# Four conditioning pieces of layer 1, regrouped: two behind each feed-forward stage of layer 0

## The diff under test

The pieces `ada1_0` and `ada1_1` are both streamed and computed in the norm of `hidden00`, `ada1_2` and `ada1_3` in that of `hidden01`; `out00` and `out01` have none. The first two are turned and biased in the norm of `out01`, the other two at the start of `project1`. The number of blocks, their sizes and the arithmetic on them stay.

```diff
-ADA_IN_NORM = ["out00", "hidden00", "out01", "hidden01"]
+ADA_IN_NORM = {"hidden00": (0, 1), "hidden01": (2, 3)}
+ADA_TURNED = {"out01": (0, 1)}
...
-           ("out00", "ab_out", 8), ("ada1_0", "ada1", KD, 0), ("hidden00", "ffn0", 0), ("ada1_1", "ada1", KD, KD),
-           ("out01", "ab_out", 8), ("ada1_2", "ada1", KD, 2 * KD), ("hidden01", "ffn0", 0), ("ada1_3", "ada1", KD, 3 * KD),
+           ("out00", "ab_out", 8), ("hidden00", "ffn0", 0), ("ada1_0", "ada1", KD, 0), ("ada1_1", "ada1", KD, KD),
+           ("out01", "ab_out", 8), ("hidden01", "ffn0", 0), ("ada1_2", "ada1", KD, 2 * KD), ("ada1_3", "ada1", KD, 3 * KD),
...
                 if l == 1:
+                    ada_turn(1, 2)
                     ada_turn(1, 3)
...
-                piece = ADA_IN_NORM.index(name) if name in ADA_IN_NORM else None
...
-                if piece:
-                    ada_turn(1, piece - 1)
+                for n in ADA_TURNED.get(name, ()):
+                    ada_turn(1, n)
...
-                if piece is not None:
-                    ada_in_norm(piece)
+                for n in ADA_IN_NORM.get(name, ()):
+                    ada_in_norm(n)
...
-                if name in ADA_IN_NORM:
-                    n = ADA_IN_NORM.index(name)
+                for n in ADA_IN_NORM.get(name, ()):
                     keep_ada(1, n, first_block(f"ada1_{n}") + KD)
...
                 if l == 1:
+                    biased(1, 2)
                     biased(1, 3)
...
-                if name in ADA_IN_NORM[1:]:
-                    biased(1, ADA_IN_NORM.index(name) - 1)
+                for n in ADA_TURNED.get(name, ()):
+                    biased(1, n)
```

## What the kernel has to compute

```python
for l in range(DEPTH):
    mod = (silu(c) @ ada_w[l] + ada_b[l])[:, None, :]
    mod_c = (silu(c_ctx) @ ada_w[l] + ada_b[l])[None, None, :]
    sh1, sc1, g1, sh2, sc2, g2 = split(mod, 6)        # and the same of mod_c
    h, hc = x * (1.0 + sc1) + sh1, xc * (1.0 + csc1) + csh1
    y, yc = mixer(h, hc, ...)                         # ends in the output product
    x = layer_norm(ALPHA * x + g1 * y, ln1_g, ln1_b)
    x = layer_norm(ALPHA * x + g2 * swiglu(x * (1.0 + sc2) + sh2, ...), ln2_g, ln2_b)
    ...                                               # in layer 0 the context tokens too
```

## Where the time went without the edit

| what | value |
|---|---|
| median of 3 runs | 3855.55 us |
| profiled execution | 3852.96 us |
| its span | 3851.1 us |
| TensorE busy | 3505.1 us (91%) |
| VectorE busy | 2161.2 us (56%) |
| ScalarE busy | 1226.0 us (32%) |
| chain that ended last, TensorE's share | 85% |
| HBM read | 510.37 MB, 133 GB/s over the span |

### One profiled run, no edit

The page is one execution under the profiler, slowest core; times in us unless marked ns, Lnnn a source line. Parts: engine busy times, 40 slices in busy tenths (PEclk is TensorE's granted clock), DMA queues, the critical chain, the costliest instruction groups (busy, mean ns, idle before and its releaser), DMA issues.

```text
span 3851.1 us, 59762 instructions
## 1 busy us (share of the span) xinstructions
PE 3505.1 (91%) x21992; PEld 3056.0 (79%) x21992; DVE 2161.2 (56%) x3899; ACT 1226.0 (32%) x1840; POOL 93.5 (2%) x135
## 2 busy tenths in 40 slices
PE   7998998999889996679999999998758999999998
PEld 3567988967689765579999989986658899899997
DVE  2444545543455223866666666664396666666665
ACT  1223424421244212013444144443201444324444
POOL 0200000000000000200000000000020000000000
PEclk9999999999999987858999599999885899959999
DMA  7304545552145321203555045543120355504553
GB/s 268 135 10 172 185 169 186 185 197 88 44 148 185 127 77 44 88 0 118 187 185 186 21 158 185 186 160 120 60 77 0 136 185 186 188 2 174 186 187 128
DMA packets 140460, 512.94 MB, mean 133 GB/s; under 512 B 15904, under 2 KB 15904, under 8 KB 139584
## 3 DMA queue, kind: packets, MB, share of 16 engines
q1 hardware_dynamic: 139712, 507.48, 37.6%
q0 software_dynamic: 640, 4.00, 0.3%
HBM read 510.37 MB, written 1.05 MB: 133 GB/s over the span
## 4 chain that ended last, share of the span: by engine, by line
PE 85%; DVE 9%; ACT 2%; issue 1%; DMA 1%; PEld 1%; DVEq 0%; ACTq 0%; POOL 0%; PEldq 0%; SPq 0%; POOLq 0%
PE ps L878 29%; PE ps L936 22%; PE ps L1119 10%; PE ps L869 4%; PE ps L755 4%; PE ps L713 3%; PE ps L758 1%; PE ps L850 1%; PE ps L822 1%; PE ps L838 1%; PE ps L1081 1%; PE ps L907 1%; PE ps L901 1%; DVE arena L1530 1%; PE ps L718 1%
## 5 line engine op out<-in xcount | busy, mean ns | idle before, releaser
L1728 DVE TENSOR_TENSOR w_split<-ring,w_split 128x1024 fp32r<-128x1024 f32 x710 | 869.3, 1226 | 689.5 <-ACT w_split L1405 666.2
L878 PEld LDWEIGHTS ps<-x_split,w_split 128*128 128x128 f32 x9312 | 1170.5, 194 | 72.9 <-issue 48.0
L878 PE MATMUL ps<-x_split,w_split 128*128 128x256 f32 x9312 | 1179.7, 285 | 46.1 <-DVE w_split L1728 46.1
L1405 ACT ACTIVATE w_split<-ring 128x1024 fp32r<-128x1024 f32 x710 | 751.0, 1060 | 1126.8 <-PE ps L878 677.3
L936 PE MATMUL ps<-w_split,h_split 128*128 128x512 f32 x3864 | 934.3, 391 | 0.0
L936 PEld LDWEIGHTS ps<-w_split,h_split 128*128 128x128 f32 x3864 | 706.0, 188 | 133.7
L1119 PE MATMUL ps<-arena 128*128 128x64 bf16 x3072 | 373.6, 302 | 16.3 <-DVE arena L2019 16.3
L1119 PEld LDWEIGHTS ps<-arena 128*128 128x128 bf16 x3072 | 372.7, 146 | 17.6 <-issue 17.6
L1436 ACT ACTIVATE arena<-ps 128x512 f32 x128 | 77.1, 602 | 328.2 <-PE ps L1119 328.2
L1749 DVE TENSOR_TENSOR x<-x,arena 128x256 f32<-128x256 f32 x256 | 158.3, 618 | 16.6 <-ACT x L1411 16.6
L869 PE MATMUL ps<-arena,ring 128*128 128x256 f32 (+1 forms) x672 | 150.1, 386 | 9.2 <-DVEq L1524 7.1
(11 more groups left out here) (258 smaller groups left out, 2423.6 us busy)
## 6 DMA issues: line engine op xcount, KB each, us to landing
ring<-in_peer_u SPq DMA_DIRECT2D x256, 512.0 KB, 3.2
ring<-in_peer_v SPq DMA_DIRECT2D x256, 512.0 KB, 3.2
ring<-in_ffn_in SPq DMA_DIRECT2D x132, 512.0 KB, 3.2
ring<-in_ada SPq DMA_DIRECT2D x96, 512.0 KB, 4.5
ring<-in_ffn_out SPq DMA_DIRECT2D x66, 512.0 KB, 3.2
ring<-in_pq SPq DMA_DIRECT2D x32, 512.0 KB, 3.2
ring<-in_ml_in SPq DMA_DIRECT2D x26, 512.0 KB, 3.2
ring<-in_cd_in SPq DMA_DIRECT2D x22, 512.0 KB, 3.4
```

What stands on the lines that cost most here:

```text
L878: last = mm(dst, w_split[:, w, wp, at:at + P], rhs[rp], start=(first and i == 0), stop=(final and i == 2), skip_group_check=shared)
L1405: f(w_split[:, w, 0, :], ring[:, slot, :], ACT.Copy).then_inc(w_high, 1)
L1728: v.tensor_tensor(w_split[:, w, 1, :], ring[:, slot, :], w_split[:, w, 0, :].bitcast(F32), ALU.subtract).then_inc(w_low, 1)
```

## Expected

TensorE was taken to bound the kernel, but to wait for weights where the change acts. Blocks 20.5 us plus turns 1.0 us less 0.8 us returned gave 20.7 us more: 3876 us, range 3869 to 3882 us.

## Measured

Slower: a run takes 0.63% more time than it did.

The changed kernel takes 3880.24 us (median of 4 runs, 3879.34 to 3883.91), beside 3856.24 us of the kernel before in the same comparison: ratio 1.0063, 95% interval 1.0051 to 1.0076, or 24.0 us more. The forecast was 3876 us, range 3869 to 3882 us.

What follows compares the result with a forecast made beforehand.

Steps and rivals of the forecast that it cites:

- The wait for the ring: Ends of layer 0's feed-forward stages: TensorE already waits for weights; the ring holds six of a piece's eight blocks.
- 1.28 us a block, 10.2 us a place: Both feed-forward ends: 0.64 us waiting plus 0.64 us matmul per block; eight blocks cost 10.2 us, twice 20.5 us.
- 1.0 us of turns: Opening of layer 1's projection: two turns instead of one add about 1.0 us.
- Nothing to gain behind the output products: Behind layer 0's output products: removed work was hidden; only the opening 144 matmuls shorten, 0.4 us at each of two places.
- the sum: Whole kernel: 20.5 us of blocks plus 1.0 of turns less 0.8 returned, 20.7 us slower.
- a lower clock: Whole kernel, no place given: a clock starting lower was one way to the range's high end, 3882 us.
- The other side: Norm's tail and modulation hide the extra blocks; time stays about 3855 us; chance of within 0.2% was 0.04.

Runs made afterwards that it cites:

- second trace: The changed kernel run once more with no edit, for its trace: 3878.92 us, ratio 1.0049 to the kernel before.
- second half of the change alone: Against the changed kernel, pieces 0 and 1 put back as before; pieces 2 and 3 stay behind the second feed-forward stage: 3871.41 us, ratio 1.0037.
- first half of the change alone: Against the changed kernel, pieces 2 and 3 put back as before; pieces 0 and 1 stay behind the first feed-forward stage: 3867.27 us, ratio 1.0030.

## Looking back

### Why the prediction was right

**The main cause.** The two pieces that moved were free where they were and are paid for where they went. The two places are the ends of layer 0's feed-forward stages, first that of the context tokens, then that of the latent ones. Sixteen blocks of 512 KB, eight at each place, are now fetched while TensorE waits for them, and the next stage cannot begin before the last of them is copied. In a pair of executions that were equal to 0.04 us up to the first moved piece, the changed kernel's span was 23.7 us longer, and 20.3 us of that lie between the first output norm and layer 1's feed-forward norm: 7.6 us at the first place (10.05 us until the output product starts, less 2.5 us by its clock), 13.1 us at the second, and 0.4 us back elsewhere. With the transfers of two of the four pieces left out, eight blocks at each place, and their matmuls, copies and turns kept, the two places were 13.4 us shorter; the kernel took 3859.86 us instead of 3880.24 us, of which some 7 us lie elsewhere. So most of the added time is the wait for transfers. The rest is TensorE's: back to back, without transfers, the matmuls of eight blocks take 4.83 us at the first place and 3.64 us at the second, and there the next product still starts 4.5 and 4.0 us later than before the change.

**The wait for the ring (held).** The prediction said that TensorE already stood waiting for transfers at the end of both feed-forward stages, since the ring holds six blocks and a piece has eight, and that every further block would cost a whole transfer. The changed kernel's trace has ten paced blocks at each place, where there were two, and the step between them is 1.28 us whether a block's matmuls take 0.64 us or, at the low clock, 1.08 us. (By the code a slot is fetched again once the block six places earlier has been used, not five as the description of the kernel has it; six is what the argument needs.)

**1.28 us a block, 10.2 us a place (held at the first, too small at the second).** The price of a block was read from conditioning blocks near the start of the span, and eight blocks at each place make 10.2 us. At the first place the output product started 10.05 us later in the equal pair, 9.9 us in the other. At the second, the projection of layer 1 started 12.5 us later in the equal pair, against the forecast 10.2 us of blocks and 1.0 us of turns. The turn cost 0.85 us more (1.85 against 1.00 us); one block among the ten came 2.1 to 2.5 us after the one ahead of it instead of 1.28 us, in all three traces with sixteen whole blocks at that place. In the first trace of the changed kernel it is the block at 817.83 us, 2.11 us after the one at 815.72 us. In each of the three traces a transfer of 0.02 MB of the program's own instructions falls at about the start of the block ahead of the late one: in the microsecond from 815 us here, from 813 us in the second trace (late block at 815.97 us), from 806 us with the second half of the change alone (late block at 808.69 us). The view of the transfers from 815 to 816 us (queue, packets, MB, share of the 16 transfer engines):

```profile
q8 instruction: 1, 0.02, 6.4%
```

With three quarters of the matmuls of two pieces left out, this transfer lies between 805 and 808 us, ahead of the conditioning blocks, and no block is late. That it delays the block fits these four traces; no run tested it.

**Nothing to gain behind the output products (held).** The prediction read from layer 1, which has no piece behind its output product, that taking the pieces away there would return only some 0.4 us at each place. From the variance matmuls to the first feed-forward matmul the changed kernel takes 15.09 us against 15.10 us; in the equal pair the two stretches that lost a piece are 0.08 and 0.36 us shorter, 0.44 us in all instead of 0.8 us.

**What the sum left out, and where it was lucky.** It had 20.7 us, the stretches show 20.3 us, and the kernel became slower by 24.0 us. That sum and stretches meet so closely is luck in part: the first place was to cost 10.2 us and its stretch grew by 7.6 us, the second 11.2 us and it grew by 13.1 us, and the two misses nearly cancel. The rest lies outside the stretches of the change, most of it in the clock: in both traces of the changed kernel the output product of the third layer opened at the low clock and took 29.95 us, 27.86 us in those of the kernel before. This is 2.1 us; with small amounts around it the third layer up to its output norm takes 2.7 us more, and 0.7 us come later. The prediction had named a lower clock as a way to the high end of its range, but did not say where. The opposite happened at layer 0's second output product, 27.86 us in both traces of the changed kernel and 30.3 us before; but with the first half of the change alone, and the same sixteen blocks ahead of it, it took 30.34 us. That the change causes these shifts is not shown.

**The other side (did not happen).** The prediction's way to no change was that the tail of the norm, the work of ScalarE and VectorE that ends it, would hide the blocks. At the first place ScalarE's last write of that tail ends at 539.22 + 3.30 = 542.52 us, and the next stage starts at 553.96 us.

**The rate of the transfers.** In the stretch from 20 to 40 us of the kernel before, which is paced by the same kind of blocks, the transfer engines moved 409 GB/s at a share of 1.03. The Trainium skill, "DMA: Bandwidth & Descriptors", section "Specifications", gives about 358 GB/s as the limit from HBM for one core, half of what two cores share, and 435 GB/s as the ceiling of the fabric. The trace does not agree with the first as a limit for this core, and lies under the second. By the first a block would take an estimated 1.46 us (524,288 bytes over 358 GB/s), and the traces have 1.28 us.

### What to carry to other kernels

A ring that is full when an engine turns away from it hides only what it holds: six blocks here were ready at once, and each block that the change put behind them cost its transfer, 1.28 us, because no slot came free during the norm (the transfer engines stood at a share of 0.18). Before work with weights of its own is moved into a wait, compare the blocks it adds with the slots of the ring, and look at what the wait ends on; beside an output product the next feed-forward stage is held by ScalarE and VectorE for 15.1 us, so eight blocks fit there, while behind a feed-forward stage even the first eight were not quite hidden. Where single executions of one kernel differ by more than the effect looked for, take the difference from stretches, in a pair that agrees ahead of the change.

### What the runs showed of the hardware

The moment at which TensorE's granted clock rises is worth several microseconds and differs between executions: up to the variance matmuls of the first output norm, where all kernels of this study have the same matmuls, eight executions took 312.42 to 317.36 us. From 170 to 180 us, in the attention of layer 0, the clock was 0.87 in the first trace of the kernel before and 0.50, its 1.2 GHz level, in the first trace of the changed one. In the second traces of both kernels it was 0.58 and 0.59 there, and they agree up to that point to 0.04 us.

Four matmuls that write 32 rows each of one bank ran side by side: a block of eight instructions and one of two of them showed 1.08 and 1.06 us at the low clock. And 64 such instructions back to back took 3.64 us at the second place, 0.46 us a block, although a block that is released by its transfer shows 0.64 us at the high clock: the busy time of a paced block is not its cost. Matmuls over all 128 rows with the same 256 columns took 3.72 us for 16 at the high clock, so eight of those would be 1.86 us.
